# Attention of a two-layer decoder: pairs of heads on half tiles, value products with the features in front, another order of weight tiles

**Trace summary.** The page is one execution under the profiler, slowest core; times in us unless marked ns, Lnnn a source line. Parts: engine busy times, 40 slices in busy tenths (PEclk is TensorE's granted clock), DMA queues, the critical chain, the costliest instruction groups (busy, mean ns, idle before and its releaser), DMA issues.

```text
span 1698.7 us, 24785 instructions
## 1 busy us (share of the span) xinstructions
PE 1628.7 (96%) x9348; PEld 1408.5 (83%) x9348; DVE 1322.0 (78%) x1206; ACT 1001.4 (59%) x813; POOL 102.1 (6%) x47
## 2 busy tenths in 40 slices
PE   6997999989999999889999999999999999999998
PEld 6995899978889898778888888888888888888886
DVE  5675654568677777488888898888898988988887
ACT  4653533343333333357777777777777777777775
POOL 0000000003132231000000000000000000000000
PEclk9998999999999999889999999999999999999999
DMA  7352455535051332479999999999999999999993
GB/s 285 125 188 96 174 196 181 206 147 223 26 198 71 151 124 100 198 280 357 370 389 366 379 386 369 365 384 380 378 374 377 383 374 368 384 368 378 407 362 113
DMA packets 66235, 466.34 MB, mean 275 GB/s; under 512 B 7408, under 2 KB 7664, under 8 KB 11152
## 3 DMA queue, kind: packets, MB, share of 16 engines
q1 hardware_dynamic: 64224, 458.80, 69.8%
q0 software_dynamic: 1968, 6.95, 1.6%
HBM read 459.43 MB, written 6.29 MB: 274 GB/s over the span
## 4 chain that ended last, share of the span: by engine, by line
PE 60%; issue 34%; POOL 4%; DVE 1%; ACT 1%; POOLq 0%; DVEq 0%
PE ps L539 19%; PE ps L541 19%; PE ps L540 19%; POOL arena L1557 4%; PE ps L823 1%; PE ps L715 0%; PE ps L775 0%; PE ps L741 0%; PE ps L811 0%; PE ps L868 0%; PE ps L729 0%; ACT hn L889 0%; DVE arena L1310 0%; PE ps L791 0%; DVE hT L1159 0%
## 5 line engine op out<-in xcount | busy, mean ns | idle before, releaser
L1132 DVE TENSOR_TENSOR split<-raw,split 128x2048 fp32r<-128x2048 f32 x373 | 861.1, 2314 | 180.5 <-ACT split L904 176.0
L904 ACT CAST split<-raw 128x2048 fp32r<-128x2048 f32 x373 | 712.8, 1911 | 324.6 <-PE ps L541 323.9
L539 PE MATMUL ps<-split,frarena 128*128 128x512 f32 (+1 forms) x1624 | 621.8, 383 | 4.9 <-DVE arena L1310 3.6
L541 PE MATMUL ps<-split,frarena 128*128 128x512 f32 (+1 forms) x1624 | 614.2, 378 | 0.0
L540 PE MATMUL ps<-split,frarena 128*128 128x512 f32 (+1 forms) x1624 | 614.2, 378 | 0.0
L539 PEld LDWEIGHTS ps<-split,frarena 128*128 128x128 f32 x1624 | 305.0, 188 | 63.7 <-issue 6.8
L541 PEld LDWEIGHTS ps<-split,frarena 128*128 128x128 f32 x1624 | 304.9, 188 | 59.3
L540 PEld LDWEIGHTS ps<-split,frarena 128*128 128x128 f32 x1624 | 305.3, 188 | 55.5
L539 PE MATMUL ps<-hT,split 128*128 128x256 f32 x672 | 189.5, 282 | 14.6 <-DVE arena L1310 8.2
L540 PE MATMUL ps<-hT,split 128*128 128x256 f32 x672 | 187.2, 279 | 0.0
L541 PE MATMUL ps<-hT,split 128*128 128x256 f32 x672 | 187.1, 278 | 0.0
(11 more groups left out here) (203 smaller groups left out, 1316.4 us busy)
## 6 DMA issues: line engine op xcount, KB each, us to landing
raw<-in_moe_w_gate SPq DMA_DIRECT2D x96, 1024.0 KB, 5.8
raw<-in_moe_w_up SPq DMA_DIRECT2D x96, 1024.0 KB, 6.5
raw<-in_moe_w_down SPq DMA_DIRECT2D x88, 1024.0 KB, 6.4
raw<-in_w_kv SPq DMA_DIRECT2D x24, 1024.0 KB, 6.4
raw<-in_hgrn_w_in SPq DMA_DIRECT2D x16, 1024.0 KB, 5.8
cst<-in_moe_w_up SPq DMA_DIRECT2D x16, 1024.0 KB, 6.5
cst<-in_moe_w_down SPq DMA_DIRECT2D x16, 1024.0 KB, 5.3
raw<-in_dil_w_q SPq DMA_DIRECT2D x12, 1024.0 KB, 5.8
```

The source lines that it names most:

```text
L539: mm(out, stationary(0), moving(0), start=start, stop=False, **more)
L541: return mm(out, stationary(1), moving(0), start=False, stop=stop, **more)
L904: nc.scalar.copy(split[:, SPLIT_OF[n], 0, :], raw_of(n)).then_inc(hi_ready, 1)
L1132: v.tensor_tensor(split[:, s, 1, :], raw_of(n), split[:, s, 0, :].bitcast(F32), ALU.subtract).then_inc(split_ready, 1)
```

**Old kernel.**

| | us |
|---|---|
| median of three runs | 1703.31 |
| the profiled execution, its own time | 1700.56 |
| its span in the trace | 1698.7 |
| matrix engine busy (PE) | 1628.7 (96%) |
| vector engine busy (DVE) | 1322.0 (78%) |
| scalar engine busy (ACT) | 1001.4 (59%) |
| GpSimd busy (POOL) | 102.1 (6%) |

**Task.**

```python
keys, values = rope(h_kv @ w_kv[keys]), h_kv @ w_kv[values]       # three branches each
q = rope(hn @ w_q)                                                 # three branches
for i, dil in enumerate((1, 4, 16)):                               # banded, causal, strided
    s = q_i @ k_i.T * 64 ** -0.5      where (t - key) % dil == 0 and 0 <= t - key <= 128 * dil
    o_i, lse_i = softmax(s) @ v_i, logsumexp(s)
o = sum_i softmax_i(lse)[i] * o_i      # equals one softmax over the keys of all three branches
h = h + o @ w_out
```

**Patch.** The tiles of a group come in the order key 0, query 0, key 1, value 0, query 1, key 2, query 2, value 1, value 2; the value products go to banks 2, 3 and 0. A unit is now a pair of heads for one half of the queries, the second half first: four units in place of eight. Score products of the two heads alternate between the partition halves 0 to 63 and 64 to 127. The vector engine divides the probabilities by their row sum before they are transposed (`normalise`); the transposes go into the banks of the scores. In the value product the value block is the stationary operand and the turned probabilities move, so the output has the features of the two heads on the 128 partitions and is copied straight into `mixedT`; the 16 transposes ahead of the output projection are gone, and most of that tile's rounding and rest are made during the last group. The first tile of the next group is taken whole, ahead of the last two turns. The last rotation's addition is on the vector engine in place of GpSimd. The later gains are loaded after the attention, as their place holds probabilities.

```diff
-UNITS = 8
+UNITS = 4
+ATT = [("k", 0), ("q", 0), ("k", 1), ("v", 0), ("q", 1), ("k", 2), ("q", 2), ("v", 1), ("v", 2)]
+V_BANKS = [2, 3, 0]
...
+        def unit(u):
+            return u // 2, 1 - u % 2
+        def score_bank(u, x, at, n):
+            c = 512 * (4 + 2 * x if unit(u)[1] else 2 + x) + at
+            return ps[:, c:c + n]
...
             sp.wait_ge(hn_ready[2], 4 * TT)
+            load_moe(0, range(RAWS), MOE)
+            sp.wait_ge(o_evac, GROUPS * UNITS + 1)
             load_gain(4, 0)
             load_gain(5, 1)
-            load_moe(0, range(RAWS), MOE)
-            sp.wait_ge(o_evac, GROUPS * UNITS)
...
-                for j in range(1, 2 * NBR):
-                    if j >= 2:
-                        pe.wait_ge(kq_read, g * 6 + (j - 1))
-                    feature_major(j % 2, AT + j, hTkv if j < NBR else hT, g, 9)
+                kq = 1
+                for n in range(1, 8):
+                    kind, b = ATT[n]
+                    if kind == "v":
+                        token_major(V_BANKS[b], AT + n, hTkv, g, 9)
+                        continue
+                    if kq == 1:
+                        pe.wait_ge(o_evac, g * UNITS + 1)
+                    else:
+                        pe.wait_ge(kq_read, g * 6 + (kq - 1))
+                    feature_major(kq % 2, AT + n, hTkv if kind == "k" else hT, g, 9)
+                    kq += 1
                 def scores(u):
...
+                        for x in range(2):
+                            a = HEAD * x
+                            last = mm(score_bank(u, x, b * n, n), qbuf[b][a:a + HEAD, pair, qt * P:(qt + 1) * P],
+                                      kbuf[b][a:a + HEAD, pair, 0:n], start=True, stop=True)
                 def turn(u):
+                    for x in range(2):
+                        pe.wait_ge(p_ready, g * 2 * UNITS + (2 * u + x + 1))
+                        for j in range(NBR * (qt + 1)):
+                            last = nc.tensor.transpose(score_bank(u, x, j * P, P), prob[qt][:, x, j * P:(j + 1) * P], ident)
+                        last.then_inc(pT_ready, 1)
                 def values(u):
-                        last = mm(bank(7)[:, 0:HEAD], probT[qt][:, j, :], vbuf[:, kt, b, hd * HEAD:(hd + 1) * HEAD],
-                                  start=(j == 0), stop=(j == n - 1))
+                        for x in range(2):
+                            hd = 2 * pair + x
+                            last = mm(ps[HEAD * x:HEAD * (x + 1), 512 + u * P:512 + (u + 1) * P],
+                                      vbuf[:, kt, b, hd * HEAD:(hd + 1) * HEAD], probT[qt][:, x, j, :],
+                                      start=(j == 0), stop=(j == n - 1), skip_group_check=True)
...
                 pe.wait_ge(rope_done, g * 6 + 6)
                 scores(0)
+                pe.wait_ge(va_copied, g * 3 + 2)
                 scores(1)
+                pe.wait_ge(kq_read, g * 6 + 5)
+                token_major(V_BANKS[2], AT + 8, hTkv, g, 9)
                 turn(0)
+                turn(1)
                 pe.wait_ge(va_copied, g * 3 + 3)
-                for u in range(2, UNITS + 2):
-                    if u < UNITS:
-                        scores(u)
-                    if more and u >= UNITS:
-                        feature_major(0, AT + 9, hTkv, g, 9, halves=(u - UNITS,))
-                    if u - 1 < UNITS:
-                        turn(u - 1)
-                    values(u - 2)
+                values(0)
+                scores(2)
+                values(1)
+                scores(3)
+                if more:
+                    feature_major(0, AT + 9, hTkv, g, 9)
+                turn(2)
+                turn(3)
+                values(2)
+                values(3)
-            mixer_projection(1, AT_OUT, [(o_evac, GROUPS * UNITS)] * TT)
+            pe.wait_ge(mixedT_ready[1], 3)
+            pe.wait_ge(o_evac, GROUPS * UNITS + 1)
+            output_rows([at_rows(0)], start=True)
+            output_rows([at_rows(1)])
+            pe.wait_ge(mixedT_ready[1], 5)
+            output_rows([at_rows(2), at_rows(3)], first_done=proj_out[1])
...
+                def output(u):
+                    act.wait_ge(pv_ready, g * UNITS + (u + 1))
+                    nc.scalar.copy(mixedT[:, bass.ds(g * 2 + pair, 1), qt * P:(qt + 1) * P].rearrange("p x s -> p (x s)"),
+                                   ps[:, 512 + u * P:512 + (u + 1) * P]).then_inc(o_evac, 1)
...
+                if not more:
+                    act.wait_ge(o_evac, (GROUPS - 1) * UNITS + 1)
+                    for j in range(3):
+                        mixedT_cast(2 * j, 2)
...
+                if j == 5:
+                    dve.wait_ge(kq_read, g * 6 + 6)
+                    v.tensor_tensor(buf, buf, rot, ALU.add).then_inc(rope_done, 1)
...
+                def normalise(u):
+                    for x in range(2):
+                        c = slice(2 * u + x, 2 * u + x + 1)
+                        dve.wait_ge(exp_ready, g * 2 * UNITS + (2 * u + x + 1))
+                        own(v.reciprocal(rowinv[:, c], rowsum[:, c]))
+                        v.tensor_scalar(prob[qt][:, x, :], prob[qt][:, x, :], rowinv[:, c], None, ALU.mult).then_inc(p_ready, 1)
...
                 lo(AT + 2, g, 9)
-                for j in range(1, 2 * NBR):
-                    lo(AT + 2 + j, g, 9)
-                    rope(j, AT + j, g, 9)
-                lo(AT + 2 + 2 * NBR, g, 9)
+                lo(AT + 3, g, 9)
+                rope(1, AT + 1, g, 9)
+                lo(AT + 4, g, 9)
+                rope(2, AT + 2, g, 9)
+                lo(AT + 5, g, 9)
+                for j, n in ((3, 4), (4, 5), (5, 6)):
+                    lo(AT + n + 2, g, 9)
+                    rope(j, AT + n, g, 9)
+                row_max(0)
+                row_max(1)
+                normalise(0)
+                normalise(1)
+                turned(0)
+                turned(1)
                 lo(AT + 9, g, 9)
+                row_max(2)
+                row_max(3)
+                normalise(2)
+                normalise(3)
+                turned(2)
+                turned(3)
+                lo(AT + 10, g, 9)
                 if more:
                     rope(0, AT + 9, g, 9)
```

More of the change, by code:

```diff
@@ L291, in trunk_kernel @@
         rot = take(2, S)
[L292 to L297, removed]
+        prob = [take(2, NBR * P), gain[:, :, :].rearrange("p a b -> p (a b)")[:, 0:4 * NBR * P].rearrange("p (a b) -> p a b", a=2)]
+        probT = [take(2, NBR, P), take(2, NBR * 2, P)]
+        mixedT = hn[:, :, :].rearrange("p a b -> p (a b)").rearrange("p (k s) -> p k s", k=KT)
+        rowmax = sb("rowmax", [P, 2 * UNITS])
+        negmax = sb("negmax", [P, 2 * UNITS])
+        rowsum = sb("rowsum", [P, 2 * UNITS])
+        rowinv = sb("rowinv", [P, 2 * UNITS])
         take = carve()
@@ L373, in trunk_kernel @@
         kq_read, rope_done, va_copied = sem("kq_read"), sem("rope_done"), sem("va_copied")
-        s_ready, max_ready, exp_ready = sem("s_ready"), sem("max_ready"), sem("exp_ready")
+        s_ready, max_ready, exp_ready, p_ready = sem("s_ready"), sem("max_ready"), sem("exp_ready"), sem("p_ready")
         pT_ready, pT_dve, pT_act, pv_ready, o_evac = (sem("pT_ready"), sem("pT_dve"), sem("pT_act"), sem("pv_ready"),
@@ L439, in load_att @@
             def load_att(g, first, **loop):
-                for j in range(3 * NBR):
-                    w, c = ((w_kv, 0), (w_q, 0), (w_kv, NBR * GROUPS))[j // NBR]
-                    load(first + j, w, g + (c + j % NBR * GROUPS), **loop)
+                for j, (kind, b) in enumerate(ATT):
+                    w, c = {"k": (w_kv, 0), "q": (w_q, 0), "v": (w_kv, NBR * GROUPS)}[kind]
+                    load(first + j, w, g + (c + b * GROUPS), **loop)
             def load_moe(e, js, first, **loop):
@@ L694, in head_group @@
             def head_group(g, more):
-                for j in range(1, 2 * NBR):
-                    if j >= 2:
-                        pe.wait_ge(kq_read, g * 6 + (j - 1))
-                    feature_major(j % 2, AT + j, hTkv if j < NBR else hT, g, 9)
-                def v_slot(b):
-                    if b < 2:
-                        pe.wait_ge(kq_read, g * 6 + (5 + b))
-                    else:
-                        pe.wait_ge(va_copied, g * 3 + 1)
-                    token_major(b % 2, AT + 2 * NBR + b, hTkv, g, 9)
+                kq = 1
@@ L709, in scores @@
                 def scores(u):
-                    hd, qt = u // 2, u % 2
-                    a = HEAD * (hd % 2)
+                    pair, qt = unit(u)
                     n = (qt + 1) * P
                     for b in range(NBR):
-                        c = 512 * (2 + qt) + b * n
-                        last = mm(ps[:, c:c + n], qbuf[b][a:a + HEAD, hd // 2, qt * P:(qt + 1) * P],
-                                  kbuf[b][a:a + HEAD, hd // 2, 0:n], start=True, stop=True)
+                        for x in range(2):
+                            a = HEAD * x
```

(178 more changed lines are left out.)

**Forecast.** The matrix engine was taken to set the pace where the change acts. Savings of 4 x 9 + 4 - 3 = 37 us, less 1 us for hand-overs, gave 1667 us, between 1655 and 1684.

**Outcome.** The kernel now needs 2.5% less time.

| | before | after |
|---|---|---|
| median of four runs, us | 1702.84 | 1659.72 (1656.58 to 1662.75) |
| ratio, 95% interval | | 0.9747 (0.9731 to 0.9763) |
| span of the profiled execution, us | 1698.7 | 1658.7 |

What follows compares the result with a forecast made beforehand.

Steps and rivals of the forecast that it cites:

- The matrix engine sets the pace of the attention: Attention: the matrix engine bounds a group of four heads at 78.0 us, 51 us of it nine weight tiles.
- Five microseconds a group by setting value tiles between the rotated ones: Seven tiles ahead of the scores: fewer waits for rotations and splits, from about 45.4 to about 40 us a group.
- Four microseconds a group in the attention itself, the counts of products being the same: Scores, turns and values: four longer units replace eight short dependent ones, 4 to 5 us saved a group, counted as 4.
- Division hidden under the tiles, but not in the last group: Dividing probabilities: some 5 us more vector work a group, mostly under tiles; the last group gives back 3 us.
- One microsecond for new hand-overs: Whole kernel: 1 us taken off the forecast saving for new hand-overs.
- The way to a slower kernel: Attention pairs: max, exponential, division, turn and copy become one uncovered serial chain, 6 us or more a group; about 1712 us.

**Why the total was forecast well and two of its parts were not.**

**The main cause.** The change took 43.1 us off (1702.84 to 1659.72 us), and the largest share is the matrix engine's own time in the attention: 7.3 of the 11.6 us that an inner group saved. Two heads of a unit alternate between halves of the array, so their products run beside each other: six score products with 256 columns take the 1.49 us that three took before. Half as many units also mean fewer changes between scores, turns and values, by the estimate below the smaller share. With the same products run one head after the other and cut into twice as many value and score stretches the kernel took 1676.73 us: 17 us, of the 43, came back. A group of four heads then took 71.6 us in place of 66.4; it was 78.0 us before. Of those 5.2 us, 2.9 came with the heads in turn (1.4 us in the scores, 1.5 in the values, each put back alone) and 2.3 only with the stretches cut too. From the lengths of stretches a start costs an estimated 0.2 us, so some 0.7 us of this last part are the four more starts and the rest is again products that no longer overlap; no run parts the two.

**The matrix engine sets the pace of the attention.** Right in the main. Before the change the matrix engine waited in an inner group about 4 of 78 us, for rotations and splits on the vector engine. The vector engine's busy time rose by 2 us over the whole kernel while the time fell by 43.

**Five microseconds a group by setting value tiles between the rotated ones.** The size was nearly right and the reason wrong. The seven tiles ahead of the scores went from 44.5 to 40.2 us, 4.3 us; the forecast had 45.4 and 40. It counted the gain for all four groups, but the first one saved 2.4 us. With the old order put back alone the kernel took 1660.82 us, a ratio of 0.9752 against 0.9747, and an inner group 0.6 us more. The step that failed is the one that gave the whole gain to the order: it walked the new order with the new banks and the new place of the first tile, and never the old order with these. Value tiles need no rotation, so at the end of the stretch they absorb whatever the rotations are late, if they have banks of their own; with the old order and banks 0 and 1 it was 1666.93 us, 1.6 us more a group. The other 2.1 us fit the head start of the first rotation, 2.0 us, which before stood behind the last output on the vector engine; that was read from the timelines and not tried alone.

**Four microseconds a group in the attention itself, the counts of products being the same.** Mis-sized: it was 7.3 us (22.2 to 14.9). The forecast's own start was 20.8 us; its reading of the units ended at 528.6, ahead of the last value products of the group (528.72 to 529.98). The counts are the same, but a count prices nothing when two products share the array: three score products took 1.49 us before, and so do six after. Scores and values took 17.2 us a group before and 9.2 after, and 1.1 us of that came back as waits. The six products of two heads, in turn but in one stretch, took 2.03 us. The Trainium skill, "TensorEngine Tiling (Array Packing)", section Key Properties, states that different tiles of the array can execute in parallel, and that "Changing tiling mode (not just tile) drains the TensorE". On the first the runs agree: 1.49 against 2.03 us for six products on alternating and on successive halves. On the second they show only that a stretch of scores or values has a start of about 0.2 us; that this is a drain, and not another cost of a start, no run here tells apart. With the heads in turn and the value and score stretches cut, the attention part took 21.1 us, so 1.1 of the 7.3 us stay without a run of their own.

**Division hidden under the tiles, but not in the last group.** The trace bears it out. In the inner groups the turns behind a whole tile begin without a recorded wait for the division. In the last group, with no tile to stand in front, the matrix engine idled 2.74 us until the divided probabilities were there, and the turns and values behind it ran at a lower granted clock (0.93 in the whole stretch and 0.76 from these turns to the output projection, where full speed is 2.4 GHz and the lower level 1.2; 1.00 up to the projection before the change). The stretch from the last group's scores to the output projection still fell from 33.3 to 24.8 us, a saving of 8.5 us where about 5 was forecast, since the attention itself gained more.

**One microsecond for new hand-overs.** Too small: 3.1 us were lost from the projection to the first expert product. The gains have to wait for the attention, since their place holds probabilities, and were asked for behind seven expert tiles. With the gain loads ahead of the last five of these the kernel took 1655.37 us (ratio 0.9725), and that stretch fell from 53.3 to 48.0 us. So the change as made leaves about 4 us lying.

**The way to a slower kernel,** one serial chain for each pair that the tiles do not cover, was seen only as the 2.74 us of the last group. The 1712 us given for it do not come out of its own terms: 6 us a group on four groups would be 24 us above the old time.

That the total came near is in part luck, as the errors offset each other. The tiles saved 15.3 us over the four groups where 20 were forecast, and the attention with the end of the last group 30.4 us where 17 were. The stages behind it lost 3.1 us where 1 was allowed, and in the profiled runs, whose spans differ by 40.0 us, 2.5 us were lost ahead of the attention, where nothing was changed.

**What to carry to other kernels.**

Before giving a gain to one part of a change, walk the old arrangement of that part inside the new kernel: here the new tile order looked like 5 us a group and was 0.6, as the banks, and likely the first rotation, had already taken the slack. Let small products on different halves of the array alternate: in turn they overlap only in part, and cut into a stretch for each head not at all. Then count the stretches of one shape, each of which has a start of its own, and not only the products. When a buffer is reused and its later load must wait, look at what is asked for ahead of it in the same queue.

**What the runs showed of the hardware that was not expected.**

- Six float32 score products (64 partitions, 256 columns) took 1.49 us with the two partition halves alternating and 2.03 us with three and three; six with 128 columns took 0.86 against 1.19 us.
- Value products (64 columns of weights, 128 moving) went from 0.81 to 1.07 us for six of them and from 1.46 to 2.36 us for twelve when the output halves no longer alternated.
- Cutting four stretches of scores and values into eight, with nothing else changed but the heads in turn, took the same 30 products from about 6.7 us (as the two runs with heads in turn had them) to 9.2 us. In the 9.2 us a stretch of one head was as long as one of two alternating heads.
- A wait of 1.5 us in the norm behind the attention came with far more than that: the stretch from the projection to the experts was 5.3 us longer, and the granted clock right behind the projection 0.58 where it was 0.74 without the wait.
